# A new order for the opening of a fused two-block forward pass: input load, small loads, one split unit, modulation products

## The chip, the cores and the metric

The kernel runs on one core of a Trainium2 chip. The metric is the device time of one execution in microseconds (us), as the median of several runs. All times inside an execution are counted from the start of its span, the stretch from the first to the last instruction of the program. TensorE does matrix products, VectorE and ScalarE work element by element, GpSimd (POOL) does small sums and issues loads, SyncE (SP) only issues loads. Each engine has one instruction stream and works it in order; streams meet at semaphores, which an instruction raises and another engine waits for.

## The reference, cut to what matters

The program runs a first block of two layers (attention with a Fourier branch, then a convolution layer, each followed by a gated feed-forward part) and a second block, over 256 tokens of width 1024, in float32. Only the opening is touched by the change:

```python
mod_l = jnp.split((silu_c @ ada_w[i] + ada_b[i])[:, None, :], 6, axis=-1)
h_l = modulate(rmsnorm(x, mix_norm_g[i]), mod_l[0], mod_l[1])      # h * (1 + scale) + shift
mod_c = jnp.split((silu_cc @ ada_w[i] + ada_b[i])[None, None, :], 6, axis=-1)
h_c = modulate(rmsnorm(xc, mix_norm_g[i]), mod_c[0], mod_c[1])     # xc is the context, 256 rows
q_l, k_l, v_l, f_l = split_proj(h_l @ w_in)                         # w_in: 1024 x 2560
q_c, k_c, v_c, f_c = split_proj(h_c @ w_in)
q_l, k_l = rope_heads(q_l, cos, sin), rope_heads(k_l, cos, sin)
```

So two inputs, x and the context, are normalized by rows, then scaled and shifted by columns that come out of a product with `ada_w` (the modulation), and both are multiplied by `w_in`. Later parts need a few small inputs as well: rope tables, two Fourier matrices (`four_c`, `four_w`) and four rows for a scalar lambda (`lam_in`).

## The kernel before, in words

Each engine's stream is written out by hand; there is no planner. Weights come in units of 1 MB: 4 of the 8 row blocks of a matrix by 512 columns. A unit lands in one of six buffers `w_land`; ScalarE copies it rounded to `w_hi` (`split_hi`, line 737, or in two halves by `split_half`, line 785), VectorE writes the remainder to `w_lo` (`split_lo`, line 1336, or `split_lo_half`, line 1467), and TensorE multiplies in threes (high by high, high by low, low by high: lines 2218 to 2220, helper `half`). The left side, x turned by TensorE (`turn_norm`, line 2250), is scaled and shifted by VectorE (`x_full`, line 1543), rounded by ScalarE (`x_hi`, line 865) and its remainder taken by VectorE (`x_low`, line 1549), one of 8 row blocks k at a time. `HALVED` lists the units that are split in halves.

SyncE's loads stand in this order: modulation items 0 to 3 (1 MB each, the first half of the columns of shift and scale), x (1 MB), units 0 and 1, modulation items 4 to 7 (the second half), unit 2, the context (1 MB), units 3, 4 and so on. A load waits until its buffer is free. ScalarE issues small loads from its own queue: rows that TensorE later turns to columns (`load_rows`), then `rope`, `four_c`, `four_w` and `lam_in`, ten loads that all raise `consts_in`; TensorE waits for all ten (160) ahead of four small Fourier products (line 2390).

The modulation: TensorE multiplies each item as it lands (`ada0_products`, line 2354); after four items ScalarE copies the sums out of PSUM (`ada_rows`, lines 850 and 872), TensorE turns them to columns (`ada0_sums`, line 2343), and VectorE adds the bias and forms the scale (`ada0_half`, line 1528, `scale_half`, line 1537). Items 0 to 3 serve row blocks k = 0 to 3 of x, items 4 to 7 serve k = 4 to 7. The statistics of a normalization go through three engines: ScalarE squares and sums (`norm_square`, line 757), VectorE forms the mean, POOL the power of minus one half (line 542), VectorE scales the rows (`norm_stats`, line 1380).

TensorE's order before: items 0 to 3, first sums, `turn_norm` of x, unit 0 (`x_chunk`, k = 0 to 3), items 4 to 7, the first token tile of unit 1 (256 columns of queries and 256 of the Fourier branch, k = 0 to 3), second sums, the second tile of unit 1, the Fourier products, unit 2 (k = 4 to 7 of the columns of unit 0), `turn_norm` of the context, unit 3 (k = 4 to 7 of the columns of unit 1), then unit 4 and all that follows. VectorE's order from unit 2 on is: low part of unit 2, second half of the modulation, x blocks 4 to 7, then these lines, which the change leaves as they are but for a bank:

```python
norm_stats("n_ctx", ctx_x, ctx_x)
lambda_dots()
split_lo(3)
take(0)          # rope of unit 2's result
split_lo(4)
ctx_operand()
split_lo(5)
```

ScalarE's order there is: `split_hi(2)`, the second copy of `ada_rows`, `norm_square` of the context, x blocks 4 to 7, the copy of the Fourier products (line 878), `split_hi(3)`, `split_hi(4)`, half of the context's scaling, `split_hi(5)`.

## Time and profile before

| | us |
|---|---|
| median of 3 runs | 936.53 (935.28 to 938.22) |
| the profiled execution: its own time | 936.83 |
| its span | 935.2 |
| TensorE busy (matmul) | 890.5, 95% of the span |
| VectorE busy | 716.1, 77% |
| ScalarE busy | 467.2, 50% |
| POOL busy | 138.6, 15% |
| bytes moved | 229.35 MB, 245 GB/s over the span |

The page gives for each engine the time in which it had work, not how well it used it. The opening is the only long stretch in which TensorE stands: of the 40 equal slices of the span, 23.4 us each, only the first two show it below nine tenths. The view of the chain of waits follows the last instruction back to what released it, step by step; the timelines list instructions in order of start, with the idle time of the engine before them and what ended it.

### The profile page before, as it was taken

The numbers are of one execution on the slowest core, as the hardware profiler recorded it, in microseconds if no ns is written. First come the engines' busy times: TensorE is split into PE (matmuls) and PEld (weight loads), VectorE is DVE, ScalarE is ACT, GpSimd is POOL, SyncE is SP. The second block draws the span as 40 slices with busy tenths as digits, with TensorE's granted clock in tenths as the row PEclk, the third lists the DMA queues.
The fourth block names the chain that finished last, engine by engine and source line by source line (L and its number), as shares of the span: only waits on it lengthen the run. The fifth ranks groups of instructions, "written<-read, shape, count | busy, mean of one in ns | idle before, by whom it ended". The sixth has DMA issues, their size and how long they took to land.

```text
span 935.2 us, 12539 instructions
## 1 busy us (share of the span) xinstructions
PE 890.5 (95%) x4415; PEld 704.3 (75%) x4415; DVE 716.1 (77%) x1061; ACT 467.2 (50%) x780; POOL 138.6 (15%) x205
## 2 busy tenths in 40 slices
PE   3899999999999999999999999999989999999996
PEld 1688766777888888778677888888867877878874
DVE  1598689687768768889788678668799889976674
ACT  2462358664444443473385444443355876545761
POOL 0011130315000120032201311101001200101000
PEclk9999999999999999999999999999999999999998
DMA  9996854279998898657646998898857455795001
GB/s 349 380 377 242 284 174 141 92 264 306 403 340 274 308 334 276 224 186 259 220 164 219 314 342 299 276 330 300 287 177 246 138 188 195 261 369 180 24 24 46
DMA packets 121324, 229.35 MB, mean 245 GB/s; under 512 B 8699, under 2 KB 64734, under 8 KB 121274
## 3 DMA queue, kind: packets, MB, share of 16 engines
q1 hardware_dynamic: 94800, 141.57, 43.7%
q0 software_dynamic: 24304, 86.49, 26.2%
q10 hardware_dynamic: 2170, 0.64, 0.3%
q8 instruction: 29, 0.48, 0.2%
q14 instruction: 21, 0.17, 0.1%
HBM read 227.60 MB, written 1.08 MB: 245 GB/s over the span
## 4 chain that ended last, share of the span: by engine, by line
PE 72%; DVE 13%; issue 6%; ACT 4%; DMA 3%; POOL 1%; SPq 0%; ACTq 0%; DVEq 0%; POOLq 0%
PE bank L2218 20%; PE bank L2220 20%; PE bank L2219 20%; DVE w_lo L1336 2%; PE bank L2886 2%; DMA w_land<-ev_w_in_dram 1%; DMA x<-x_dram 1%; DVE w_lo L1467 1%; DVE job_sum L1353 1%; PE bank L2673 1%; PE bank L2496 1%; DVE x L1418 1%; PE bank L2471 1%; ACT w_hi L737 1%; DVE tmp L1417 1%
## 5 line engine op out<-in xcount | busy, mean ns | idle before, releaser
L2218 PE MATMUL bank<-w_hi,xT_hi 128*128 128x512 f32 x784 | 315.2, 402 | 8.7 <-DVE xT_lo L1480 4.7
L1336 DVE TENSOR_TENSOR w_lo<-w_land,w_hi 128x2048 fp32r<-128x2048 f32 x107 | 245.5, 2298 | 81.4 <-ACT w_hi L737 81.1
L2220 PE MATMUL bank<-w_hi,xT_lo 128*128 128x512 f32 x784 | 306.5, 391 | 0.0
L2219 PE MATMUL bank<-w_lo,xT_hi 128*128 128x512 f32 x784 | 306.1, 390 | 0.0
L737 ACT ACTIVATE w_hi<-w_land 128x2048 fp32r<-128x2048 f32 x107 | 204.4, 1915 | 107.6 <-PE bank L2220 98.5
L2218 PEld LDWEIGHTS bank<-w_hi,xT_hi 128*128 128x128 f32 x784 | 147.8, 189 | 46.6 <-issue 12.3
L2220 PEld LDWEIGHTS bank<-w_hi,xT_lo 128*128 128x128 f32 x784 | 147.4, 188 | 31.8
L2219 PEld LDWEIGHTS bank<-w_lo,xT_hi 128*128 128x128 f32 x784 | 148.0, 189 | 27.9
L1353 DVE SCALAR_TENSOR_TENSOR job_sum<-a_land,silu_c,job_sum 128x1024 f32<-128x1024 f32 x112 | 144.8, 1293 | 6.6 <-DMA a_land<-ada_w_dram 2.3
L2218 PE MATMUL bank<-w_hi,hT_hi 128*128 128x512 f32 x168 | 66.4, 395 | 0.3 <-DVE w_lo L1336 0.3
L2220 PE MATMUL bank<-w_hi,hT_lo 128*128 128x512 f32 x168 | 65.5, 390 | 0.0
L2219 PE MATMUL bank<-w_lo,hT_hi 128*128 128x512 f32 x168 | 65.4, 389 | 0.0
L565 POOL DMA_DIRECT2D a_land<-ada_w_dram x40 | 29.1, 728 | 228.3 <-DVE job_sum L1353 209.7
L1043 ACT ACTIVATE silu_g<-bank 128x256 f32<-128x256 f32 x40 | 13.2, 381 | 64.1 <-PE bank L2220 64.1
L1047 ACT ACTIVATE hT_hi<-bank 128x512 fp32r<-128x512 f32 x20 | 12.0, 599 | 63.9 <-PE bank L2673 63.9
L2218 PEld LDWEIGHTS bank<-w_hi,hT_hi 128*128 128x128 f32 x168 | 31.5, 188 | 10.3 <-issue 4.0
L565 POOL DMA_DIRECT2D a_land<-mod_w_dram x24 | 17.2, 719 | 142.5 <-DVE job_sum L1353 125.6
L1811 DVE TENSOR_TENSOR hid<-silu_g,bank 128x256 f32<-128x256 f32 x44 | 16.7, 416 | 26.3 <-ACT silu_g L1043 26.3
L2220 PEld LDWEIGHTS bank<-w_hi,hT_lo 128*128 128x128 f32 x168 | 31.5, 188 | 6.7
L1467 DVE TENSOR_TENSOR w_lo<-w_land,w_hi 128x1024 fp32r<-128x1024 f32 x30 | 36.3, 1217 | 0.0
L2219 PEld LDWEIGHTS bank<-w_lo,hT_hi 128*128 128x128 f32 x168 | 31.6, 188 | 6.3
L769 ACT ACTIVATE sq_half<-x 128x512 f32<-128x512 f32 x24 | 15.1, 630 | 39.9 <-DVE x L1418 36.9
(357 smaller groups left out, 1147.0 us busy)
## 6 DMA issues: line engine op xcount, KB each, us to landing
w_land<-ffn_w_dram SPq DMA_DIRECT2D x132, 512.0 KB, 5.3
a_land<-ada_w_dram POOLq DMA_DIRECT2D x40, 1024.0 KB, 5.8
a_land<-mod_w_dram POOLq DMA_DIRECT2D x24, 1024.0 KB, 5.9
w_land<-od_pw_w_dram SPq DMA_DIRECT2D x24, 512.0 KB, 4.7
w_land<-ev_w_in_dram SPq DMA_DIRECT2D x20, 512.0 KB, 10.9
w_land<-ada_w_dram SPq DMA_DIRECT2D x16, 512.0 KB, 9.8
a_land<-kv_mod_w_dram POOLq DMA_DIRECT2D x8, 1024.0 KB, 6.8
w_land<-rg_w_in_dram SPq DMA_DIRECT2D x16, 512.0 KB, 4.8
```

The source lines that it names most:

```text
L565: pool.dma_start(a_land[j % 2][:, :].rearrange("p (k n) -> p k n", k=2), kview(w)[:, 2 * j:2 * j + 2, bass.ds(col, D)]).then_inc(a_landed[ ...
L737: act.activation(w_hi[PLACE[u]][:, :], w_land[n % N_LAND][:, :], ACT.Copy).then_inc(s_hi, 1)
L769: act.activation(sq_half[:, n % 2, :], x[:, t, 512 * c:512 * c + 512], ACT.Square, accum_out=ss[:, 2 * t + c:2 * t + c + 1]).then_inc(sem( ...
L1043: act.activation(silu_g[:, t, :], bank[t][:, 0:256], ACT.Silu).then_inc(sem("silu_g"), 1)
L1336: dve.tensor_tensor(w_lo[PLACE[u]][:, :], w_land[n % N_LAND][:, :], w_hi[PLACE[u]][:, :].bitcast(F32), ALU.subtract).then_inc(s_lo, 1)
L1353: ins = dve.scalar_tensor_tensor(out=job_sum[:, :], in0=w, scalar=silu_c[:, c, n:n + 1], in1=job_sum[:, :], op0=ALU.mult, op1=ALU.add)
L1467: return dve.tensor_tensor(w_lo[PLACE[u]][:, cols], w_land[n % N_LAND][:, cols], w_hi[PLACE[u]][:, cols].bitcast(F32), ALU.subtract)
L1811: dve.tensor_tensor(hid[:, t, :], silu_g[:, t, :], bank[t][:, 256:512], ALU.mult).then_inc(sem("hid"), 1)
L2218: pe.matmul(dst, hi, whi, start=start, stop=False)
L2219: pe.matmul(dst, hi, wlo, start=False, stop=False)
L2220: return pe.matmul(dst, lo, whi, start=False, stop=stop)
L2886: ins = pe.matmul(bank[6 + g % 2][:, 256 * e:256 * e + 256], rg_w[n][:, h, k, P * e:P * e + P], uc[:, 2 * h + k, :], start=k == 0, stop=k ...
```

## The change

Nothing is computed otherwise; orders and queues change, and one unit is split in halves.

- **SyncE's queue.** x is loaded second, after modulation item 0, and no longer fifth.
- **Small loads.** `four_c`, `four_w`, `lam_in` and `rope`, ten loads, go from ScalarE's queue to POOL's, after POOL's power for the statistics of x and before the one for the context.
- **ScalarE.** The squares of x come before the third group of `load_rows`. The second copy of `ada_rows` and the copy of the Fourier products come before unit 2's high part; that is now written in halves, with x block 4 between them and blocks 5 to 7 behind them; `norm_square` of the context comes after block 7, no longer before block 4.
- **VectorE.** Statistics and scaled rows of x first, then the second group of columns, then the first half of the modulation. Unit 2's low part, before a whole one ahead of the second half of the modulation, is now two halves between the steps of x blocks 4 to 7 (`x_quarter(4, 2)`). The order inside `x_quarter` shifts by a step.
- **TensorE.** x is turned after items 0 to 2 and before item 3. Items 4 and 5 come before the first tile of unit 1, items 6 and 7 behind it, then the Fourier products, the second sums, the second tile of unit 1, unit 2 in pieces as `x_chunk`, unit 3, and only then `turn_norm` of the context (before: unit 2, the turn, unit 3). The second sums go to bank 4 and the Fourier products to bank 5, the other way round than before.

```diff
@@ -167,7 +167,7 @@
          ("n_ffn1", TILED), ("ffn1", {"part": 3}),
          ("n_rg", TILED), ("n_final", {"rstd": 1}), ("rg", SPLIT), ("rg_out", PRODUCT), ("n_kv", TILED), ("n_att", {"tr": 2 * KT, **SPLIT}),
          ("ao", {"tr": 2 * KT, "hi": 6, "lo": 6}), ("att_out", PRODUCT), ("n_last", RESCALED)]
-HALVED = [0, BASE["out"] + 5, BASE["ffn0"] + 2, BASE["pw1"] + 1, BASE["pw1"] + 2, BASE["pw2"] + 5, BASE["ffn1"] + 2, BASE["rg_in"] + 1, BASE["rg_in"] + 2,
+HALVED = [0, 2, BASE["out"] + 5, BASE["ffn0"] + 2, BASE["pw1"] + 1, BASE["pw1"] + 2, BASE["pw2"] + 5, BASE["ffn1"] + 2, BASE["rg_in"] + 1, BASE["rg_in"] + 2,
           BASE["rg_out"] + 5, BASE["kv"] + 2, BASE["att_in"] + 6, BASE["att_in"] + 7, BASE["att_in"] + 8, BASE["att_in"] + 9]
 STEPS_BEFORE = {}
 _seen = {}
@@ -464,9 +464,10 @@
                     return [(v[:, :, g, :], kview(ada[0])[:, 2 * a:2 * a + 2, bass.ds(g * D + 512 * h, 512)]) for g in range(2)]
                 return parts
 
-            for a in range(4):
+            load_item(0, ada_half(0, 0))
+            sp.dma_start(x[:, :, :], t_in["x"][0].rearrange("(t p) d -> p t d", p=P)).then_inc(sem("x_in"), 16)
+            for a in range(1, 4):
                 load_item(a, ada_half(a, 0))
-            sp.dma_start(x[:, :, :], t_in["x"][0].rearrange("(t p) d -> p t d", p=P)).then_inc(sem("x_in"), 16)
 
             in_cols = [lambda j: cols_half(w_in, 0, j), lambda j: cols_pair(w_in, 512, w_in, 3 * DIFF_W, j),
                        lambda j: cols_half(w_in, 768, j), lambda j: cols_half(w_in, 1280, j),
@@ -600,6 +601,14 @@
             mod = [t_in["mod_w_2"][n] for n in range(2)]
 
             pow_half("n_x", NT)
+            pool.dma_start(four_c[:, :, :], t_in["k_dft64"].rearrange("c p n -> p c n")).then_inc(sem("consts_in"), 16)
+            pool.wait_ge(sem("filled"), 4)
+            for g in range(4):
+                r = 64 * (g % 2)
+                pool.dma_start(four_w[r:r + 64, g // 2, r:r + 64], t_in["ev_fourier_w"][0, g]).then_inc(sem("consts_in"), 16)
+            for n, name in enumerate(("ev_lambda_q1", "ev_lambda_k1", "ev_lambda_q2", "ev_lambda_k2")):
+                pool.dma_start(lam_in[:, n, :], t_in[name][0:1, :].broadcast_to([P, 64])).then_inc(sem("consts_in"), 16)
+            pool.dma_start(rope[:, :, :, :], t_in["k_rope"].rearrange("(t p) c d -> p t c d", p=P)).then_inc(sem("consts_in"), 16)
             pow_half("n_ctx", NT)
             for q in range(3):
                 load_job(q, ada[0], (q + 2) * D, range(2))
@@ -844,19 +853,11 @@
             act.wait_ge(sem("filled"), 1)
             act.activation(silu_pad[:, :, 0:2], pcol[:, COL["c"]:COL["c"] + 16].rearrange("p (c k) -> p k c", c=2),
                            ACT.Silu).then_inc(sem("silu_pad"), 1)
+            act.wait_ge(sem("x_in"), 16)
+            norm_square("n_x", x, xn)
             load_rows(2)
-            act.dma_start(rope[:, :, :, :], t_in["k_rope"].rearrange("(t p) c d -> p t c d", p=P)).then_inc(sem("consts_in"), 16)
             act.wait_ge(sem("ada0_used"), ADA0 // 2)
             act.activation(ada_rows[:, 0, :], bank[0][:, :], ACT.Copy).then_inc(sem("ada0_rows"), 1)
-            act.wait_ge(sem("x_in"), 16)
-            norm_square("n_x", x, xn)
-            act.dma_start(four_c[:, :, :], t_in["k_dft64"].rearrange("c p n -> p c n")).then_inc(sem("consts_in"), 16)
-            act.wait_ge(sem("filled"), 4)
-            for g in range(4):
-                r = 64 * (g % 2)
-                act.dma_start(four_w[r:r + 64, g // 2, r:r + 64], t_in["ev_fourier_w"][0, g]).then_inc(sem("consts_in"), 16)
-            for n, name in enumerate(("ev_lambda_q1", "ev_lambda_k1", "ev_lambda_q2", "ev_lambda_k2")):
-                act.dma_start(lam_in[:, n, :], t_in[name][0:1, :].broadcast_to([P, 64])).then_inc(sem("consts_in"), 16)
 
             def x_hi(ks):
 
@@ -867,15 +868,17 @@
             split_halves(0)
             x_hi(range(4))
             split_hi(1)
-            split_hi(2)
             act.wait_ge(sem("ada0_used"), ADA0)
             act.activation(ada_rows[:, 1, :], bank[4][:, :], ACT.Copy).then_inc(sem("ada0_rows"), 1)
+            act.wait_ge(sem("four_gmm"), 1)
+            act.activation(four_g[:, :, :, :].rearrange("p c f n -> p (c f n)"), bank[5][:, :], ACT.Copy).then_inc(sem("four_gs"), 1)
+            split_half(2, 0)
+            x_hi((4,))
+            split_half(2, 1)
+            x_hi(range(5, KT))
             act.wait_ge(sem("ctx_in"), 16)
             act.wait_ge(*seen("rstd", "n_x", 1))
             norm_square("n_ctx", ctx_x, ctx_junk)
-            x_hi(range(4, KT))
-            act.wait_ge(sem("four_gmm"), 1)
-            act.activation(four_g[:, :, :, :].rearrange("p c f n -> p (c f n)"), bank[4][:, :], ACT.Copy).then_inc(sem("four_gs"), 1)
 
             def ctx_operand():
 
@@ -1551,30 +1554,25 @@
             def x_quarter(k, u):
 
                 x_full(k)
-                x_full(k + 1)
                 split_lo_half(u, 0, half_ready(u)).then_inc(sem("w_lo_half"), 1)
                 x_low(k)
+                x_full(k + 1)
+                x_full(k + 2)
                 x_low(k + 1)
                 split_lo_half(u, 1, (s_hi, u + 1)).then_inc(s_lo, 1)
-                x_full(k + 2)
+                x_low(k + 2)
                 x_full(k + 3)
-                x_low(k + 2)
                 x_low(k + 3)
 
+            norm_stats("n_x", x, xn)
+            rows_turned(1, bank[5])
             ada0_half(0, bank[2])
-            rows_turned(1, bank[5])
-            norm_stats("n_x", x, xn)
             scale_half(0)
             x_quarter(0, 0)
             split_lo(1)
-            split_lo(2)
-            ada0_half(1, bank[5])
+            ada0_half(1, bank[4])
             scale_half(1)
-            for k in range(4, KT):
-                x_full(k)
-                if k > 4:
-                    x_low(k - 1)
-            x_low(KT - 1)
+            x_quarter(4, 2)
 
             def ctx_operand():
 
@@ -1591,7 +1589,7 @@
                                       ALU.subtract).then_inc(sem("lo"), 1)
 
             def lambda_dots():
-                rows_turned(2, bank[5])
+                rows_turned(2, bank[4])
                 dve.wait_ge(sem("consts_in"), 160)
                 for n in range(2):
                     dve.tensor_tensor_reduce(lam_junk[:, n, :], lam_in[:, 2 * n, :], lam_in[:, 2 * n + 1, :], 1.0, 0.0,
@@ -2356,47 +2354,50 @@
                 ins.then_inc(sem("ada0_used"), 1)
 
             pe.wait_ge(sem("silu_pad"), 1)
-            for a in range(4):
+            for a in range(3):
                 ada0_products(a)
+            turn_rows(1, bank[5])
+            pe.wait_ge(sem("cols_in"), 2)
+            turn_norm("n_x", xn, bank[4:8])
+            ada0_products(3)
             pe.wait_ge(sem("ada_sel"), 1)
             pe.wait_ge(sem("ada0_rows"), 1)
             ada0_sums(0, bank[2])
-            turn_rows(1, bank[5])
-            pe.wait_ge(sem("cols_in"), 2)
-            turn_norm("n_x", xn, bank[4:8])
-
-            def x_chunk():
-
-                pe.wait_ge(sem("w_lo_half"), 1)
-                half(0, 0, xT_hi, xT_lo, bank[0:2], None, "n_x", range(NT), (0, 1))
-                unit_wait(0)
-                half(0, 0, xT_hi, xT_lo, bank[0:2], s_used, "n_x", range(NT), (2, 3))
-
-            x_chunk()
+
+            def x_chunk(u, j, n):
+
+                pe.wait_ge(sem("w_lo_half"), n)
+                half(u, j, xT_hi, xT_lo, bank[0:2], None, "n_x", range(NT), (0,))
+                half(u, j, xT_hi, xT_lo, bank[0:2], None, "n_x", range(NT), (1,))
+                unit_wait(u)
+                half(u, j, xT_hi, xT_lo, bank[0:2], s_used, "n_x", range(NT), (2, 3))
+
+            x_chunk(0, 0, 1)
             pe.wait_ge(*seen("full", "n_x", 4))
-            for a in range(4, ADA0):
+            for a in (4, 5):
                 ada0_products(a)
             pe.wait_ge(sem("ada0_cols"), 2)
             unit_wait(1)
             half(1, 0, xT_hi, xT_lo, bank[2:4], None, None, (0,))
-            pe.wait_ge(sem("ada0_rows"), 2)
-            ada0_sums(1, bank[5])
-            half(1, 0, xT_hi, xT_lo, bank[2:4], s_used, None, (1,))
-            pe.wait_ge(sem("ada0_cols"), 4)
-            turn_rows(2, bank[5])
+            for a in (6, 7):
+                ada0_products(a)
             pe.wait_ge(sem("consts_in"), 160)
             for m in range(2):
                 for f in range(2):
-                    ins = pe.matmul(bank[4][:, 256 * m + P * f:256 * m + P * f + P], four_c[:, m, :], four_w[:, f, :],
+                    ins = pe.matmul(bank[5][:, 256 * m + P * f:256 * m + P * f + P], four_c[:, m, :], four_w[:, f, :],
                                     start=True, stop=True)
             ins.then_inc(sem("four_gmm"), 1)
-            unit_wait(2)
-            half(2, 1, xT_hi, xT_lo, bank[0:2], s_used, "n_x")
+            pe.wait_ge(sem("ada0_rows"), 2)
+            ada0_sums(1, bank[4])
+            half(1, 0, xT_hi, xT_lo, bank[2:4], s_used, None, (1,))
+            pe.wait_ge(sem("ada0_cols"), 4)
+            turn_rows(2, bank[4])
+            x_chunk(2, 1, 2)
+            unit_wait(3)
+            half(3, 1, xT_hi, xT_lo, bank[2:4], s_used)
             pe.wait_ge(sem("four_gs"), 1)
             pe.wait_ge(sem("cols_in"), 3)
             turn_norm("n_ctx", ctx_x, bank[4:8])
-            unit_wait(3)
-            half(3, 1, xT_hi, xT_lo, bank[2:4], s_used)
 
             def turn_heads(c):
 
```

## Rows read from the trace of the kernel before

**Rows 1.** The page's slices (busy tenths, 40 slices) and its chain's shares by engine.
```profile
PE   3899999999999999999999999999989999999996
...
PE 72%; DVE 13%; issue 6%; ACT 4%; DMA 3%; POOL 1%; SPq 0%; ACTq 0%; DVEq 0%; POOLq 0%
```

**Rows 2.** Chain of waits, first 140 us: start, duration (us), what.
```profile
5.54 11.84 DMA x<-x_dram
...
27.82 11.84 DMA w_land<-ev_w_in_dram
39.69 1.93 ACT w_hi L737
```

**Rows 3.** Busy time by stretch, with TensorE's granted clock, DMA share and GB/s.
```profile
8.00:20.00 12.00, 7.53 (x42) 2.35 (x42) 1.08 (x6) 3.49 (x8) 0.05 (x1) 1.00 1.06 402
...
25.00:29.00 4.00, 3.84 (x14) 2.93 (x13) 3.94 (x8) 1.22 (x4) 0.00 (x0) 0.65 0.85 271
...
21.00:27.00 6.00, 4.59 (x18) 4.11 (x19) 4.89 (x10) 2.62 (x4) 0.00 (x0) 0.50 1.04 350
...
36.00:37.00 1.00, 0.00 (x0) 0.00 (x0) 0.00 (x0) 0.00 (x0) 0.00 (x0) 1.00 1.09 430
697.00:699.00 2.00, 0.08 (x1) 0.11 (x2) 1.97 (x6) 1.01 (x4) 0.00 (x0) 1.00 0.52 139
...
700.00:704.00 4.00, 3.72 (x14) 3.20 (x15) 3.64 (x10) 1.64 (x4) 2.72 (x5) 0.57 0.64 234
```

**Rows 4.** TensorE's timeline, 10 to 61 us (start, duration, line, tiles, idle before).
```profile
10.02 5.98 PE L2354 MATMUL bank<-w_land,silu_pad 128*32 128x512 f32 x32 [0.75 <-ACT silu_pad L845]
...
22.25 3.65 PE L2250 MATMUL bank<-ident,xn 128*128 128x128 f32 x16 [4.25 <-DVE xn L1380]
...
32.52 2.78 PE L2354 MATMUL bank<-w_land,silu_pad 128*32 128x512 f32 x24
...
37.20 1.06 PE L2354 MATMUL bank<-w_land,silu_pad 128*32 128x512 f32 x8 [1.90 <-DMA w_land<-ada_w_dram]
...
42.14 1.05 PE L2343 MATMUL bank<-ada_sel,ada_rows 128*128 128x4 f32 x8 [0.92 <-ACT ada_rows L872]
...
45.99 1.08 PE L2390 MATMUL bank<-four_w,four_c 128*128 128x128 f32 x8
...
52.40 1.91 PE L2250 MATMUL bank<-ident,ctx_x 128*128 128x128 f32 x16
...
54.07 0.48 PE L2218 MATMUL bank<-w_hi,xT_hi 128*128 128x512 f32 x1
...
60.08 0.47 PE L2218 MATMUL bank<-w_hi,xT_hi 128*128 128x512 f32 x1 [0.32 <-DVE w_lo L1336]
```

**Rows 5.** ScalarE's timeline, 41 to 45 us.
```profile
41.51 0.58 ACT L872 ACTIVATE ada_rows<-bank 128x512 f32<-128x512 f32 x1
42.18 1.06 ACT L757 ACTIVATE ctx_junk<-ctx_x 128x1024 f32<-128x1024 f32 x1
...
44.19 0.19 ACT L757 ACTIVATION_READ_ACCUMULATOR ctx_junk<-ctx_x 128x1 f32 x1
```

**Rows 6.** VectorE's timeline, 24 to 58 us.
```profile
24.36 1.22 DVE L1467 TENSOR_TENSOR w_lo<-w_land,w_hi 128x1024 fp32r<-128x1024 f32 x1
...
44.50 1.00 DVE L1543 TENSOR_SCALAR xfull<-bank,a_col,mcol 128x256 f32<-128x256 f32 x2
...
47.68 0.42 DVE L1549 TENSOR_TENSOR xT_lo<-xfull,xT_hi 128x256 fp32r<-128x256 f32 x1 [0.15 <-ACT xT_hi L865]
...
49.01 1.42 DVE L1380 TENSOR_SCALAR ctx_x<-ctx_x,rstd 128x1024 f32<-128x1024 f32 x2 [0.82 <-POOL rstd L542]
...
51.08 2.28 DVE L1336 TENSOR_TENSOR w_lo<-w_land,w_hi 128x2048 fp32r<-128x2048 f32 x1
...
57.65 2.29 DVE L1336 TENSOR_TENSOR w_lo<-w_land,w_hi 128x2048 fp32r<-128x2048 f32 x1
```

**Rows 7.** POOL's timeline, two loads of the modulation after the context's power.
```profile
48.92 1.72 POOL L565 DMA_DIRECT2D a_land<-ada_w_dram  x2
```

## The prediction, made before the result was known

> **What bounds the kernel now.** I read the page first. In its 40 slices [rows 1] TensorE is below nine tenths only in the first two slices and near the end, and the chain of work that ended last is 72% TensorE. So a microsecond won or lost before TensorE's dense work begins should reach the end almost whole; one moved behind it is lost in cover. Next the chain of waits of the opening [rows 2]: x is in flight from 5.54 to 17.38, and unit 2 from 27.82 to 39.66; behind it stands ScalarE's high part (39.69), and behind that VectorE's low part. The stretches [rows 3] say why these flights are long: from 8 to 20 us the DMA share is 1.06 at 402 GB/s. The stream is full, so 1 MB costs about 2.6 us whatever its place, and a load that moves forward pushes the others back. TensorE's timeline [rows 4] then gives the limits one by one: it stands 4.25 us for the scaled x, 1.90 us for modulation item 7, whose products end at 38.2, 0.92 us for the second copy of the sums, and once more 0.32 us ahead of unit 4 at 60.08. From there it has work nearly without a break. The start of unit 4 is therefore my yardstick: before it is 60.08 us.
>
> **x second.** Three items of 1 MB that stood ahead of x now stand behind it: x lands near 17.4 - 3 x 2.6 = 9.5 us, modulation item 3 near 17.4. Statistics and scaled x are then ready by about 15, while TensorE takes items 0 to 2. Behind item 3 remain its products, the copy of the sums (0.58 in [rows 5]), the sums (1.05 in [rows 4]) and some 0.6 of column work. If TensorE runs at its upper clock level, the turn of x takes 1.9 (as the context's in [rows 4]) from 16.2 to 18.1, item 3 a third of 2.78 [rows 4], to 19.0, and the first x block starts at 21.4; with 24.36 as the first half of unit 0's low part [rows 6], it started near 23.4 before. These 2 us are worth nothing: the next limit is item 7, which cannot land sooner, since the same bytes are ahead of it. Its products still end near 38.2.
>
> **Small loads on POOL's queue.** Ten issues at about 0.9 us (two loads on this queue take 1.72 [rows 7]) stand between POOL's power for x and that for the context, and end near 22 us; the context's power is not wanted before 49. Rope, Fourier and lambda are wanted after 38. I cost this at nothing. If they were late, TensorE would stand at the Fourier products ahead of the second sums. In the stretch from 25 to 29 us, where lambda's four broadcasts land, the stream gives 271 GB/s in place of 402 [rows 3], a loss of 4 x (1 - 271/402) = 1.3 us. Moved to another queue this loss may stay (0) or go (-1.3). I take 0, as bytes and descriptors stay. No row shows loads of this kind on POOL's queue. The Trainium skill, page "DMA: Bandwidth & Descriptors", section "Issuing engines are not separate DMA queues", says that loads started by different engines run on the same 16 DMA engines and interleave, and that spreading them saves issue time alone. By that rule the sum stands as it is; if the dip belonged to the queue, it would be 1.3 us smaller.
>
> **Unit 1, Fourier products and second sums.** From item 7's end (38.2): Fourier products 1.08 [rows 4], under which ScalarE's copy (0.58) hides, sums 1.05, columns 0.6: x block 4 starts at 40.9. Before it started at 44.50 [rows 6], because ScalarE first made unit 2's high part and VectorE its low part. That is a gain of 3.6 us at this place.
>
> **Unit 2 in halves.** Blocks 4 to 7 took from 44.50 to 47.68 + 0.42 = 48.10, that is 3.6. Now two half splits of 1.22 [rows 6] stand between them: 3.6 + 2.44 = 6.0, up to some 6.5 with hand-overs. ScalarE can begin unit 2's first half at 39.9, just after it lands. So block 7's low part ends near 47.2, and unit 2 on TensorE, which follows block by block, ends near 49.4; before, the context's turn stood right behind it at 52.40. Here the opening is 2.8 us ahead.
>
> **The context's statistics.** This is what I think decides. Before, ScalarE took the context's squares from 42.18 to 44.38 [rows 5], while VectorE was busy with other work. Now they stand behind x block 7's high part, at 46.9, and end at 49.1. VectorE has nothing else ahead of them in its order: mean, POOL's power and scaled rows follow. Mean with its hand-over 0.3, the wait for POOL's power 0.82 and the scaling 1.42 [rows 6] make 2.5: 51.6. Then comes the lambda work, 0.7 (between the scaled context at 50.43 and the split at 51.08 in [rows 6]), to 52.4, and only then unit 3's low part, 2.28, to 54.7. It ended at 53.36 before, while TensorE was turning the context. Behind the waiting VectorE instruction are thus unit 3's low part, rope and unit 4's low part, and TensorE waits for all three. TensorE, done with unit 2 at 49.4, stands 5.3 us for unit 3. Unit 3 itself took 54.07 to 60.08 - 0.32 = 59.76, some 5.5 to its last start; it now ends near 60.2, and the context's turn, now behind it, takes 1.9: unit 4 starts at 62.1. VectorE's rope and low part of unit 4 (53.36 to 59.94 before, 6.6) are ready at 61.4, so they do not add. Against 60.08 this is **+2.0 us**.
>
> **The clock.** TensorE stood 4.25 us before 22.25, and from 21 to 27 us the granted clock is 0.50, the lower level of 1.2 GHz; the 16 turns then take 3.65 in place of 1.91 [rows 4]. It stood most of 697 to 699 and has a mean of 0.57 from 700 to 704 [rows 3]; the 1.90 us before 37.20 left it at 1.00. A stand of 5.3 us is longer than either that lowered it, so I expect the lower level when unit 3 starts. From 700 to 704 the lower level cost 4 x (1 - 0.57) = 1.7 us of work at the full rate, from 21 to 27 it cost 6 x 0.5 = 3.0. Unit 3 is dense, as TensorE was from 700 to 704 (3.72 of 4 us busy): I take **+1.7**. Lower bound 0 if the level holds, upper 3.0.
>
> **Sum.** 2.0 + 1.7 = 3.7 us; hand-overs I round up to 3.8. On the profiled execution, 935.2 of span and 936.83 in all, that is 940.6; on the median of the runs, 936.53, it is **940.3**. Later slack does not take it back: the context's operands, unit 5 and the first rope steps all shift behind the same turn, and TensorE has hardly a gap after 60.08.
>
> **The rivals.**
> - *The opening's products run slow* (about 941.5). Items 0 to 2 now come 2.6 us apart and take less than that, with standing in between; before, four items took 5.98 without a break and the second half of them was faster (three items of the second half: 2.78) [rows 4]. If the level stays low until x is turned, items 2 and the turn cost 0.8 + 1.7 more, the first x block starts 1 us later than before, and with unit 1's first tile now ahead of items 6 and 7 the products of item 7 end at 39.1 to 39.7: +0.9 to +1.5 more.
> - *The stream's dip goes with the queue* (939.0, and as 3.8 - 1.3 = 2.5 it ends on the other side, not slower by what can be told). For it: the dip stands where lambda's broadcasts land. Against: they are the same descriptors. It decides if item 7's products end 1 us or more before 38.2.
> - *The clock holds* at unit 3 (938.6, no difference). Against: both earlier stands.
> - *The change does its work* (933.7). If unit 3 did not wait for the context, the 2.8 us at unit 2's end would pass on to unit 4. For it: TensorE's order puts the context's turn behind unit 3. Against: VectorE's order does not, as its statistics stand ahead of unit 3's low part.
>
> **How the numbers follow.** The forecast 0.41; slow products as well 0.25; dip gone 0.14; clock holds 0.10; work done 0.07; the rest, 0.03, goes to no difference. About 0.3% (2.8 us) is what a measurement of this kernel tells from no change. Slower: 0.41 + 0.25 = 0.66; same: 0.14 + 0.10 + 0.03 = 0.27; faster 0.07. The forecast's own range is 939.3 to 941.3. The whole range reaches down to the dip's case with some gain in hand-overs, 937.6, and up to slow products with a longer low level, 942.8; it leaves out the case of work done and parts of the last two.
>
> **What would show it.** x should land near 9.5 us and item 7's products end near 38; x block 4 should start near 41; the context's squares should stand near 47 to 49, with VectorE idle ahead of the mean; TensorE should show one stand of about 5 us, released by VectorE's low part at line 1336, then a granted clock of 0.50 in unit 3, and unit 4 near 64. I am wrong if that stand is below 3 us, if the clock stays at 1.00, or if TensorE reaches unit 4 before 61 us.

## The result, and the profile after

The changed kernel takes 941.67 us (median of 4 runs, 941.12 to 943.20) against 936.46 us for the kernel before on the same chip: a ratio of 1.0057, with a 95% interval of 1.0046 to 1.0069. It is slower by 5.2 us, where 3.8 were forecast. The profiled execution took 942.1 us, its span 940.4.

The page's slices and the chain's shares by engine answer to [rows 1]; PEclk is the granted clock of each slice.

```profile
PE   4979999999999999999989999999989999999996
...
PEclk9889999999999999999999999999999999999999
...
PE 71%; DVE 15%; issue 6%; ACT 4%; DMA 2%; POOL 0%; SPq 0%; DVEq 0%; POOLq 0%; ACTq 0%
```

There is a new dent in the third slice (47 to 70 us), and the chain holds more of VectorE (15% after 13%). Everything else looks alike, so the loss is to be looked for around 50 us. The busy time by stretch (stretch, length, then busy us and instructions of TensorE, its weight loads, VectorE, ScalarE and POOL, then granted clock, DMA share and GB/s) answers to [rows 3]:

```profile
17.00:37.00 20.00, 16.33 (x85) 10.91 (x87) 8.55 (x15) 6.07 (x8) 2.52 (x5) 0.83 1.05 369
...
23.00:25.00 2.00, 0.94 (x2) 0.83 (x3) 1.97 (x5) 0.57 (x2) 0.00 (x0) 0.50 0.90 243
...
49.40:54.30 4.90, 0.29 (x2) 0.00 (x0) 4.29 (x11) 3.13 (x2) 2.19 (x3) 0.80 1.06 411
...
54.40:59.10 4.70, 4.70 (x11) 3.73 (x12) 4.53 (x9) 0.00 (x0) 0.00 (x0) 0.50 1.03 416
```

TensorE does next to nothing from 49.4 to 54.3 us while VectorE is busy, and then works 4.7 us at a granted clock of 0.50, the 1.2 GHz level. TensorE's timeline (start, duration, line, tiles, idle before) answers to [rows 4]:

```profile
16.40 1.97 PE L2248 MATMUL bank<-ident,xn 128*128 128x128 f32 x16 [0.39 <-DVE pcol L1517]
...
36.58 1.92 PE L2352 MATMUL bank<-w_land,silu_pad 128*32 128x512 f32 x16
38.44 1.16 PE L2387 MATMUL bank<-four_w,four_c 128*128 128x128 f32 x8
...
49.30 0.39 PE L2218 MATMUL bank<-w_hi,xT_lo 128*128 128x512 f32 x1
54.38 0.80 PE L2216 MATMUL bank<-w_hi,xT_hi 128*128 128x512 f32 x1 [4.69 <-DVE w_lo L1339]
54.98 0.63 PE L2217 MATMUL bank<-w_lo,xT_hi 128*128 128x512 f32 x1
...
59.69 0.40 PE L2217 MATMUL bank<-w_lo,xT_hi 128*128 128x512 f32 x1
...
62.22 1.91 PE L2248 MATMUL bank<-ident,ctx_x 128*128 128x128 f32 x16
63.88 0.48 PE L2216 MATMUL bank<-w_hi,xT_hi 128*128 128x512 f32 x1
...
96.78 0.64 PE L2299 MATMUL bank<-job_sum,ones 128*32 128x256 f32 x8 [1.14 <-DVE job_sum L1356]
```

x is turned 6 us earlier and at the upper clock level, item 7's products end at 38.5 as before, and unit 2 ends at 49.7. Then TensorE stands 4.69 us for the low part of unit 3, and a product of unit 3 takes 0.63 us until the clock is back, 0.40 behind it. Unit 4 starts at 63.88, 3.80 later than before. The last row is one that the prediction does not have: the sums of the first modulation job of later layers wait 1.14 us for VectorE. Before, the same row began at 91.60 with no wait; here it begins 5.18 later, and behind it the stream stays between 5.2 and 6.2 late to the end. From unit 4 to this row it takes 32.90 us, and took 31.52 before.

ScalarE's timeline, for [rows 5]:

```profile
38.57 0.60 ACT L872 ACTIVATE ada_rows<-bank 128x512 f32<-128x512 f32 x1 [9.12 <-PE bank L2352]
...
46.75 1.04 ACT L766 ACTIVATE ctx_junk<-ctx_x 128x1024 f32<-128x1024 f32 x1
...
48.74 0.18 ACT L766 ACTIVATION_READ_ACCUMULATOR ctx_junk<-ctx_x 128x1 f32 x1
...
64.16 1.94 ACT L887 ACTIVATE ctx_full<-bank,mcol_ctx,b_col 128x256 f32<-128x256 f32 x4 [11.63 <-PE bank L2248]
65.97 1.93 ACT L746 ACTIVATE w_hi<-w_land 128x2048 fp32r<-128x2048 f32 x1
```

VectorE's timeline, for [rows 6]:

```profile
41.09 0.55 DVE L1546 TENSOR_SCALAR xfull<-bank,a_col,mcol 128x256 f32<-128x256 f32 x1
...
48.96 0.17 DVE L1379 TENSOR_SCALAR ms<-ss 128x2 f32<-128x2 f32 x1 [1.66 <-ACT ctx_junk L766]
49.98 1.42 DVE L1383 TENSOR_SCALAR ctx_x<-ctx_x,rstd 128x1024 f32<-128x1024 f32 x2 [0.85 <-POOL rstd L543]
...
52.05 2.28 DVE L1339 TENSOR_TENSOR w_lo<-w_land,w_hi 128x2048 fp32r<-128x2048 f32 x1
...
58.62 2.28 DVE L1339 TENSOR_TENSOR w_lo<-w_land,w_hi 128x2048 fp32r<-128x2048 f32 x1
64.16 1.90 DVE L1581 TENSOR_SCALAR ctx_full<-bank,b_col,mcol_ctx 128x256 f32<-128x256 f32 x4 [3.26 <-PE bank L2248]
67.93 2.29 DVE L1339 TENSOR_TENSOR w_lo<-w_land,w_hi 128x2048 fp32r<-128x2048 f32 x1 [1.87 <-ACT w_hi L746]
```

The same place before, on ScalarE, VectorE and TensorE:

```profile
54.35 1.93 ACT L884 ACTIVATE ctx_full<-bank,mcol_ctx,b_col 128x256 f32<-128x256 f32 x4 [2.61 <-PE bank L2250]
56.16 1.93 ACT L737 ACTIVATE w_hi<-w_land 128x2048 fp32r<-128x2048 f32 x1
...
61.66 2.28 DVE L1336 TENSOR_TENSOR w_lo<-w_land,w_hi 128x2048 fp32r<-128x2048 f32 x1
...
88.68 2.60 DVE L1353 SCALAR_TENSOR_TENSOR job_sum<-a_land,silu_c,job_sum 128x1024 f32<-128x1024 f32 x2
...
91.60 0.64 PE L2301 MATMUL bank<-job_sum,ones 128*32 128x256 f32 x8
```

The context's squares end on ScalarE at 48.9 (44.4 in [rows 5]); mean, POOL's power, scaling and unit 3's low part follow one after the other on VectorE until 54.3. The last two rows of each engine after the change show the second place: ScalarE's high part of unit 5 stands behind its share of the context's scaling, which waits 11.63 us for TensorE's turn; VectorE then waits 1.87 us for that high part, and starts unit 5's low part at 67.93, 6.27 later than before (61.66).

### The profile page after: what moved, and what is told of

It is laid out like the page before. It is cut to its first block, busy times and chain, and to the rows that moved or that the text cites. A ratio compares the mean times of both kernels' runs of the same rounds, so it can differ in the third digit from the quotient of the medians.

```text
span 940.4 us, 12542 instructions
## 1 busy us (share of the span) xinstructions
PE 891.6 (95%) x4415; PEld 703.4 (75%) x4415; DVE 717.2 (76%) x1062; ACT 467.0 (50%) x781; POOL 144.4 (15%) x215
## 4 chain that ended last, share of the span: by engine, by line
PE 71%; DVE 15%; issue 6%; ACT 4%; DMA 2%; POOL 0%; SPq 0%; DVEq 0%; POOLq 0%; ACTq 0%
PE bank L2216 20%; PE bank L2218 19%; PE bank L2217 19%; DVE w_lo L1339 2%; DVE job_sum L1356 2%; PE bank L2887 1%; DVE w_lo L1470 1%; DMA w_land<-ada_w_dram 1%; PE bank L2674 1%; PE bank L2497 1%; DVE x L1421 1%; PE bank L2472 1%; ACT w_hi L746 1%; DVE tmp L1420 1%; DMA a_land<-ada_w_dram 1%
## 5 line engine op out<-in xcount | busy, mean ns | idle before, releaser
L1470 DVE TENSOR_TENSOR w_lo<-w_land,w_hi 128x1024 fp32r<-128x1024 f32 x32 | 38.8, 1218 | 0.0
```

Of the source, the lines that this page charges most:

```text
L1470: return dve.tensor_tensor(w_lo[PLACE[u]][:, cols], w_land[n % N_LAND][:, cols], w_hi[PLACE[u]][:, cols].bitcast(F32), ALU.subtract)
```

## The experiments

**Theory 1** is the prediction's: the context's statistics come late, unit 3's low part behind them, TensorE stands, and the clock falls for it; the context's turn, now behind unit 3, no longer covers the stand. Its addition from the profile after: the turn behind unit 3 also makes ScalarE's high part of unit 5, and with it the first job's sums, late. **Theory 2**: the loads (x second, small loads on POOL's queue) cost the time. **Theory 3**: the order of turn and unit 3 alone does it.

The work right behind item 7's products starts between 37.10 (d_front_alone) and 40.46 us (f_filler) in these profiles, so the table counts from that start to the start of unit 4 (before: 38.20 to 60.08, that is 21.88). The ratio is to the runs of the kernel before on the same chip (medians 936.1 to 936.7; 4 runs beside the changed kernel, 23 to 32 beside the others).

| kernel | us | ratio, 95% interval | item 7 to unit 4 | wait ahead of the job's sums |
|---|---|---|---|---|
| after | 941.67 | 1.0057 (1.0046 to 1.0069) | 25.44 | 1.14 |
| a_turn_first | 939.39 | 1.0037 (1.0025 to 1.0049) | 22.61 | 0 |
| b_squares_early | 941.83 | 1.0048 (1.0031 to 1.0066) | 22.97 | 1.14 |
| c_both | 937.75 | 1.0017 (1.0007 to 1.0027) | 20.86 | 0 |
| h_before_unit3_first | 938.11 | 1.0026 (1.0016 to 1.0036) | 22.50 | 1.14 |
| d_front_alone | 936.87 | 1.0004 (0.9993 to 1.0016) | 21.95 | 0 |
| f_filler | 940.93 | 1.0045 (1.0032 to 1.0058) | 23.20 | 1.17 |
| g_hi5_first | 940.20 | 1.0049 (1.0035 to 1.0063) | 25.38 | 0 |
| fg_both | 938.28 | 1.0020 (1.0010 to 1.0029) | 23.19 | 0 |
| c2_mean_early | 935.64 | 0.9992 (0.9982 to 1.0001) | 19.96 | 0 |
| c2_again | 935.81 | 0.9994 (0.9984 to 1.0005) | 19.96 | 0 |
| c3_lambda_late | 935.03 | 0.9985 (0.9975 to 0.9995) | 19.39 | 0 |
| e_back_alone | 935.73 | 0.9989 (0.9980 to 0.9998) | 19.93 | 0 |

**a_turn_first.** The changed kernel, with the old order of two steps on TensorE:

```diff
-            unit_wait(3)
-            half(3, 1, xT_hi, xT_lo, bank[2:4], s_used)
             pe.wait_ge(sem("four_gs"), 1)
             pe.wait_ge(sem("cols_in"), 3)
             turn_norm("n_ctx", ctx_x, bank[4:8])
+            unit_wait(3)
+            half(3, 1, xT_hi, xT_lo, bank[2:4], s_used)
```

> The changed kernel with TensorE's old order at one place: the context's turn ahead of unit 3. Theory 1 (the context's statistics come late, and the turn behind unit 3 then has no cover): the turn falls into the stand at about 51.4 to 53.3, unit 3 starts near 54.4 as in the changed kernel, but the clock holds, and unit 4 starts near 61.0, when VectorE has its low part ready, in place of 63.9; the context's operands are in time, so the sums of the first job do not wait: 941.7 - 2.9 - 1.4 = 937.4. Theory 2 (loads: x second and the small loads on POOL's queue cost the time): 941 to 942.

Measured 939.39, some 2.3 below the changed kernel, 2 above what was expected. TensorE's timeline, turn and unit 4:

```profile
51.97 2.83 PE L2248 MATMUL bank<-ident,ctx_x 128*128 128x128 f32 x16 [1.95 <-DVE pcol L1517]
...
61.36 0.47 PE L2216 MATMUL bank<-w_hi,xT_hi 128*128 128x512 f32 x1 [0.21 <-DVE w_lo L1339]
```

The stand is 1.95 us instead of 4.69, but the turn behind it takes 2.83 us in place of 1.91: the clock fell here too. The wait ahead of the job's sums is gone. From item 7 to these sums the profile is 4.2 us shorter than the changed kernel's (54.16 for 58.34), close to what was expected; why the median shows only 2.3 of it is not known, as the other runs have no trace.

**b_squares_early.** The changed kernel, with the context's squares on ScalarE between the x blocks, where the engine had time:

```diff
-            split_half(2, 0)
+            split_halves(2)
             x_hi((4,))
-            split_half(2, 1)
-            x_hi(range(5, KT))
...
-            norm_square("n_ctx", ctx_x, ctx_junk)
+            norm_square("n_ctx", ctx_x, ctx_junk, (0,))
+            x_hi((5, 6))
+            norm_square("n_ctx", ctx_x, ctx_junk, (1,))
+            x_hi((7,))
```

The copy to `four_g` moves to just ahead of the last block as well.

> The changed kernel with the context's squares on ScalarE between x blocks 4 and 7, in its idle stretches, and unit 2's high part in one go; TensorE's order as in the changed kernel. Theory 1: the stand ahead of unit 3 falls from 4.7 to about 3.3 us; unit 4 starts near 60.3 if the clock holds, 62 if it falls; the context's operands still come late for the sums of the first job, by 1 to 2 us: 938 to 940. Theory 2: 941 to 942. Theory 3 (the order of the turn and unit 3 alone is to blame): 941.

Measured 941.83, no gain in the median: the expectation missed. TensorE's timeline:

```profile
53.23 0.79 PE L2217 MATMUL bank<-w_hi,xT_hi 128*128 128x512 f32 x1 [2.95 <-DVE w_lo L1340]
...
94.89 0.64 PE L2300 MATMUL bank<-job_sum,ones 128*32 128x256 f32 x8 [1.14 <-DVE job_sum L1357]
```

The stand shrinks by 1.7 us and the clock falls all the same (the first product takes 0.79). The way to unit 4 is 2.5 us shorter, but the wait ahead of the job's sums stays, since the turn still stands behind unit 3. The profiled execution lost clock a second time, at 121 to 125 us. Two of its seven runs took 938.0 with a mean granted clock of 0.992, the others 940.6 to 942.3 at 0.985 to 0.989.

**c_both.** a and b together.

> Both edits: squares early and the context's turn ahead of unit 3. Theory 1: the scaled context is ready near 49.8, the turn follows unit 2 at once, no stand over 1 us is left, unit 4 starts near 59.5 and the sums of the first job do not wait: 935.5 to 936.5, the kernel before or half a us under it. Theory 2: 940 to 942.

Measured 937.75; the way to unit 4 is 1.0 us shorter than before the change, no stand ahead of unit 3 or 4 is over 0.93 us and the clock holds there. Most of the 5 us is gone, but the kernel is still 1 to 2 us above the one before. Its profiled execution shows one place of that, in the busy time by stretch:

```profile
112.00:116.00 4.00, 3.74 (x26) 2.51 (x25) 0.33 (x2) 0.00 (x0) 1.12 (x2) 1.00 1.03 391
116.20:119.50 3.30, 3.16 (x11) 1.18 (x8) 2.69 (x7) 0.77 (x2) 0.00 (x0) 0.50 0.49 197
```

At the start of the attention the clock falls, and TensorE goes from 1.19 us ahead of before to 0.05 behind within 12 us; at the end it is 0.2 behind. The same fall, for 1.2 us, stands in the profile of e_back_alone below, so it does not belong to this kernel alone.

**h_before_unit3_first.** The kernel before, with the one edit of a in the other direction (unit 3 ahead of the context's turn).

> The kernel before with one part of the change: unit 3 ahead of the context's turn on TensorE. Theory 1: the statistics are in time here, so TensorE stands only about 1 us for unit 3's low part, which ends near 53.4, the clock holds, unit 4 starts near 60.9; the context's operands are late for VectorE, which makes the sums of the first job wait 1 to 2 us: 938 to 939. Theory 3 (this order alone makes the loss): 941 to 942.

Measured 938.11. TensorE's timeline:

```profile
93.22 0.64 PE L2301 MATMUL bank<-job_sum,ones 128*32 128x256 f32 x8 [1.14 <-DVE job_sum L1353]
```

The order alone makes the wait ahead of the job's sums, of the same 1.14 us, and costs some 2 us in all, without late statistics and with the clock held in unit 3: 0.62 us up to unit 4 (22.50 for 21.88) and 1.38 from there to the job's sums (32.90 for 31.52). Theory 3 has a part of the loss, not the whole.

**d_front_alone.** The kernel before, with only the change's first part: the loads of its SyncE and POOL sections, x's squares and statistics first, items 0 to 2, turn, item 3.

> The kernel before with the front of the change alone: input x second, the small loads on POOL's queue, x's statistics ahead of the modulation's columns, items 0 to 2, the turn of x, item 3. From the second modulation half on all is as before (unit 2 whole, context's squares early, context's turn ahead of unit 3). Theory 1: this part is worth nothing, x block 0 starts 1.5 us earlier, item 7's products end near 38.4 as before, unit 4 starts at 60.0 to 60.5 and the time is 936.1 to 937. Theory 2 (the loads and their queue are the loss): most of the 5 us stand here, 940 to 941.5.

Measured 936.87, no difference, and 21.95 from item 7 to unit 4. Theory 2, that most of the 5 us stand in this part, falls.

**f_filler.** The changed kernel with extra products in the stand, whose result nobody reads:

```diff
+            pe.wait_ge(*seen("full", "n_x", KT))
+            for _ in range(4):
+                pe.matmul(bank[7][:, :], ident[:, :], x[:, 0, 0:512], start=True, stop=True)
             unit_wait(3)
             half(3, 1, xT_hi, xT_lo, bank[2:4], s_used)
```

> The changed kernel with four more products of 128x512 in fp32 (identity by the first columns of x, into a bank that nobody reads) between unit 2 and unit 3 on TensorE, so that it works through most of the 4.69 us that it stood there; extra work, nothing else moves. Theory 1 has two terms, the late statistics (+2.1 us at unit 4) and the clock that fell in unit 3 (+1.7). If the clock fell because TensorE stood, it stays at the upper level in unit 3, unit 4 starts near 62.2 instead of 63.88, and the time is 939.5 to 940.5, 1.5 us below the changed kernel. If the clock has nothing to do with the stand, the granted clock is again 0.5 in unit 3, unit 4 at 63.9 or later and the time 941.7.

In the trace this did what it should, 23.20 from item 7 to unit 4 in place of 25.44, but its median is 940.93 with five runs from 940.19 to 943.05, which does not show the gain by itself. The profiled execution was the longest of them: there the clock rose later in the opening, the turn of x took 2.74 us in place of 1.97, and item 7's products ended 2 us later.

**g_hi5_first.** The changed kernel with two steps of ScalarE exchanged:

```diff
-                if c == 1:
-                    ctx_operand()
                 if c < 2:
                     split_hi(2 * c + 3)
+                if c == 1:
+                    ctx_operand()
```

> The changed kernel with ScalarE's high part of unit 5 ahead of ScalarE's half of the context's scaling. Theory 1 for the last 1.4 us: that high part stood behind a scaling that waits for TensorE's turn, VectorE's low part of unit 5 began 6.27 us later than before, and the first job's sums came 1.1 us too late for TensorE. Then unit 4 still starts near 63.9, the low part of unit 5 begins about 1.9 us earlier, TensorE's wait for the job's sums (1.14 us) is gone, and the time is near 940.5, 1.1 below the changed kernel. The rival, that the job's sums are late for another reason (VectorE's own work behind unit 5): the wait stays and the time is 941.7.

Measured 940.20. VectorE's timeline and then TensorE's:

```profile
63.47 1.90 DVE L1581 TENSOR_SCALAR ctx_full<-bank,b_col,mcol_ctx 128x256 f32<-128x256 f32 x4 [3.19 <-PE bank L2248]
65.28 2.28 DVE L1339 TENSOR_TENSOR w_lo<-w_land,w_hi 128x2048 fp32r<-128x2048 f32 x1
```

```profile
94.71 0.64 PE L2299 MATMUL bank<-job_sum,ones 128*32 128x256 f32 x8
```

VectorE goes from the context to unit 5's low part without a wait (1.81 from start to start, 3.77 in the changed kernel), TensorE's wait is gone, and from unit 4 to the job's sums it takes 31.53 us, as before the change (31.52), in place of 32.90. The median falls by 1.5 us (1.1 was expected), but the six runs reach from 939.34 to 942.93 and the interval of the ratio overlaps that of the changed kernel: it is the trace that shows the gain here, not the median.

**fg_both.** Both mends in one kernel.

> The changed kernel with both mends of the last two runs: the four filler products while TensorE stands ahead of unit 3, and ScalarE's high part of unit 5 ahead of its half of the context's scaling. Theory 1 takes the 5 us of loss as 2.1 (late statistics without cover), 1.7 (clock in unit 3) and 1.4 (the first job's sums). What is left here is the first alone, +2.1 at unit 4 in an opening whose clock rises as early as in the changed kernel, no wait ahead of the job's sums, and a time of 938.5 to 939.5. If the two costs overlap, it stays at 940 or more.

Measured 938.28 (10 runs, 937.54 to 940.02). TensorE's timeline, and below it the busy time by stretch:

```profile
49.59 3.59 PE L2398 MATMUL bank<-x,ident 128*128 128x512 f32 x8
54.44 0.50 PE L2216 MATMUL bank<-w_hi,xT_hi 128*128 128x512 f32 x1 [1.26 <-DVE w_lo L1339]
...
61.69 0.48 PE L2216 MATMUL bank<-w_hi,xT_hi 128*128 128x512 f32 x1
...
93.22 0.64 PE L2299 MATMUL bank<-job_sum,ones 128*32 128x256 f32 x8
```

```profile
52.40:59.10 6.70, 5.44 (x22) 3.87 (x21) 6.53 (x10) 1.99 (x2) 0.00 (x0) 1.00 1.04 414
```

Unit 3 starts where it started in the changed kernel (54.44 for 54.38), so its low part is as late as ever. But with TensorE kept at work the granted clock stays at 1.00, and unit 3 with the turn takes 7.25 us (54.44 to 61.69) in place of 9.50 (54.38 to 63.88). The clock's share of the loss is therefore 2.25 us. The four products are work that the kernel does not need, and it is 3.4 us faster with them and g's exchange than without. The interval (1.0010 to 1.0029) lies clear of those of f alone (from 1.0032) and of g alone (from 1.0035), so each mend is worth something beside the other.

**c2_mean_early** and **c2_again.** c_both, with the context's mean formed ahead of the last low part of x, so that POOL's power runs beside it:

```diff
                 x_low(k + 2)
                 x_full(k + 3)
+                if k == 4:
+                    norm_mean("n_ctx")
                 x_low(k + 3)
```

> The kernel with the context's squares early and its turn ahead of unit 3 (c_both), and besides the context's mean formed on VectorE ahead of the last x block's low parts, so that POOL's power is done when VectorE comes to the scaling. Theory 1: the scaled context is ready 0.8 to 1 us earlier, unit 4 starts at 57.8 to 58.6 (58.88 in c_both, 60.08 in the kernel before). If nothing takes the gain back the time is 934 to 935; if the clock falls again in the attention's start, as in c_both (0.5 at 116 to 119 us), it is 936 to 937.5.

> The kernel c2_mean_early once more, beside the other three on one chip, as its interval against the kernel before reached from 0.2% faster to no difference. Theory 1: unit 4 at 57.5 again, 935.0 to 936 at a ratio of 0.998 to 1.000; the clock may fall at other places in this execution.

Measured 935.64 and 935.81, both with an interval that just reaches no difference. TensorE's timeline of the second:

```profile
49.20 1.91 PE L2256 MATMUL bank<-ident,ctx_x 128*128 128x128 f32 x16
51.38 0.50 PE L2224 MATMUL bank<-w_hi,xT_hi 128*128 128x512 f32 x1 [0.27 <-DVE w_lo L1340]
...
58.04 0.47 PE L2224 MATMUL bank<-w_hi,xT_hi 128*128 128x512 f32 x1 [0.93 <-DVE w_lo L1340]
```

The turn runs right behind unit 2, and unit 3 waits 0.27 us.

**c3_lambda_late.** c2 with `lambda_dots` on VectorE behind unit 4's low part (the read of bank 4 stays in front).

> The kernel with early squares and mean and the context's turn ahead of unit 3 (c2_mean_early), with lambda's dots and the small softplus steps on VectorE moved behind unit 4's low part. Unit 4 started there at 57.55 after a stand of 0.93 us for that low part. Theory 1: about 0.6 us of VectorE's work leaves the way, unit 4 starts at 56.9 to 57.1 and the time is 0.4 to 0.7 below c2_mean_early, near 935.0. The rival, that VectorE's work here is already covered: no difference from c2_mean_early.

Measured 935.03, 0.15% below the kernel before (interval 0.05 to 0.25%), and the lowest median of all, though its interval overlaps those of c2 and e. Unit 4 starts at 58.09, not at 57, because item 7's products ended 1.1 us later in this execution than in c2's first; counted from there it comes 0.57 us sooner, as expected.

**e_back_alone.** c2 with the front of the kernel before: x behind four half items, the small loads on ScalarE's queue.

> The kernel c2_mean_early with its front put back as it was before the change (input x behind four half items, the small loads on ScalarE's queue, items 0 to 3 in one go, then x's turn). What is left of the change is the work from the second half of the modulation on, with the mended order. The prediction's view, that x second is worth nothing because item 7 cannot land sooner: unit 4 near 57.5 and the same time as c2_mean_early, within 0.6 us. The rival, that the front helps once the part behind it is in order: 1 to 2 us slower than c2_mean_early.

Measured 935.73, the same as c2, and 19.93 from item 7 to unit 4, in a profile whose clock fell from 116 to 119 us as in c_both:

```profile
116.00:119.00 3.00, 2.86 (x10) 1.00 (x6) 2.37 (x7) 0.77 (x2) 0.00 (x0) 0.50 0.51 202
```

The front is worth nothing here either.

## Why the prediction was right, and where it was wrong

It said slower, with 940.3 us, for a stand ahead of unit 3 and a fallen clock behind it; both are there, and the measured 941.67 is 1.4 us more. That is above the forecast's own range (939.3 to 941.3). It lies inside the whole range, up to 942.8, only by the room left for slow products in the opening, which the profile after does not show; so that part is luck. The loss that filled this room is another one, below.

- **x second: worth nothing.** Right. x landed at 9.0 (9.5 was forecast), but item 7's products ended at 38.5 and x block 4 started at 41.09 (40.9). With the small loads alone (d) it is 1.0004 of before, and c2 without both (e) is the same as c2.
- **Small loads on POOL: nothing.** Right. The dip went with the loads: 243 GB/s from 23 to 25 us, and 369 over 17 to 37 us, against 372 before. The Trainium skill, page "DMA: Bandwidth & Descriptors", section "Issuing engines are not separate DMA queues", says that loads run on the same 16 DMA engines whichever engine starts them, and that spreading them saves only the time of starting them; the trace agrees, with 369 and 372 GB/s over the same 20 us.
- **The context's statistics.** Right in its order, with each time within some 0.6 us: squares 46.75 to 48.92 (46.9 to 49.1), scaled context 51.4 (51.6), low part of unit 3 54.3 (54.7), a stand of 4.69 (5.3). At the upper clock unit 4 would have started at 54.38 + 7.25 = 61.63, so this step cost 1.55 us where 2.0 were forecast.
- **The clock.** Right in kind, too small: 2.25 us for 1.7. The mean of 0.57 of [rows 3] was the nearest row; here TensorE worked 4.7 us at 0.50. By luck the two errors cancel, and unit 4 came at 63.88, where 62.1 + 1.7 = 63.8 was forecast.
- **"Later slack does not take it back: the context's operands, unit 5 and the first rope steps all shift behind the same turn, and TensorE has hardly a gap after 60.08."** This is the step that failed. They do not all shift by the same 3.8 us, and the sum has no term for what the order behind the turn costs. ScalarE's order puts the high part of unit 5 behind its half of the context's scaling, and that behind the turn. Before, the turn stood ahead of unit 3, and ScalarE was done with both at 58.1; now it has one long wait (11.63) and does them when VectorE needs the second. VectorE waits 1.87 us more and starts unit 5's low part 6.27 us late. It makes good only some 0.8 of that: its last sums for the first job start at 94.13, 5.45 later than before. Before, they ended some 0.3 us ahead of TensorE's use; now TensorE waits 1.14 us for them. With the sums' start moved from 91.60 to 96.78 the cost of the term is 5.18 - 3.80 = 1.38 us. g takes this wait away and needs the old 31.53 us from unit 4 to the sums; h makes it in the kernel before, with the same 32.90.

So the loss is 1.55 (late statistics, which the turn no longer covers) + 2.25 (clock) + 1.38 (job's sums) = 5.18 us, with 5.21 in the medians. The three add up to the shift of the job's sums by the way they are counted; what tests them is that fg, which takes away the last two, should be at 941.67 - 3.63 = 938.04, and took 938.28.

Of the rivals, the one that says that the opening's products run slow was not seen in the profile after, but it exists: f's profiled execution had it, for 2 us. "The change does its work" needed unit 3 not to wait for the context, as in c2: there unit 2 ends 3.1 us sooner, counted from item 7's end (11.1 for 14.2), and 1.9 of that arrive at unit 4.

What stays open: why c_both, 1.0 us ahead at unit 4, is 1 to 2 us behind in its median, and why a and b show less in theirs than in their openings. The fall of the clock at 116 us accounts for 1.24 us of c_both's profiled execution; the other runs have no trace, and e has the same fall in its profile with a median 2 us lower.

## What to carry to other kernels

A step that is moved behind another on one engine takes its consumers along, and each of them stands in an order of its own: follow what is queued behind those consumers (here ScalarE's high part of unit 5) until a stream with idle time to spare is reached, and don't stop at the engine that sets the end. The stand of 4.69 us on TensorE was paid twice here, once as the stand and once as 2.25 us of slow work behind it; other ready work belongs in such a place, as f and fg show. And statistics of an input that has long landed should be taken in an idle stretch between other steps, not at the end of the line.

## What the runs showed of the hardware

- TensorE's clock was at its lower level behind stands of 4.69 us (after), 2.95 (b) and 1.95 (a), and held its upper level behind 1.26 (fg) and 0.79 (c). But it also held behind 1.90 before the change [rows 4] and behind 2.45 in h, where item 7 ran at a granted clock of 1.00 (36.8 to 38.0 us). So in these runs the length of a stand alone does not say whether the level falls:

```profile
36.82 1.07 PE L2354 MATMUL bank<-w_land,silu_pad 128*32 128x512 f32 x8 [2.45 <-DMA w_land<-ada_w_dram]
...
36.80:38.00 1.20, 1.18 (x9) 0.34 (x10) 0.00 (x0) 0.00 (x0) 0.00 (x0) 1.00 1.03 416
```

- The level can fall without a long stand. At the start of the attention TensorE waits 0.26 us in c_both and in c2_again alike, and from 112 to 116 us it was busy 3.74 of 4 us in both; in c_both the clock then fell, as shown above, in c2_again it stayed. Of the fourteen profiles four show this fall at that place (b, c_both, e and f). The rows of c2_again:

```profile
112.00:116.00 4.00, 3.74 (x24) 2.21 (x22) 1.21 (x3) 0.00 (x0) 0.25 (x1) 1.00 1.01 387
116.00:119.00 3.00, 2.65 (x17) 2.03 (x16) 2.90 (x7) 1.32 (x4) 0.00 (x0) 1.00 0.30 122
```

- One kernel's runs spread over 3 to 4 us, and the spread goes with the clock: over the 24 runs of the kernel before beside a, b, c and h, time and mean granted clock have a correlation of -0.77, from 934.51 us at 0.992 to 938.37 at 0.987. The fall at the attention's start cost 1.2 us in c_both and in e, so a gain of 1 us can be hidden by it; a median needs many runs, and a gain of that size a trace of the place as well.
